# Gate products two by two between value products, logarithm and subtraction in two pieces

### What does this kernel compute?

```python
def first_block(x, p, ...):
    ...
        u = _rmsnorm(h, ln1_g[i])
        proj = u @ w_in[i]
        q, k, v, g, g_lr, cb, cc, cx = jnp.split(proj, offsets, axis=-1)

        gate_logits = (g_lr @ w_gate_up[i] + b_gate[i]).astype(jnp.float32)
        log_a = jax.nn.log_sigmoid(gate_logits) / GATE_NORMALIZER
        ...
        o = _gla_chunked(qh, kh, vh, ah).astype(x.dtype)
        ...
    return _rmsnorm(h, lnf_g)

def reference(...):
    x = first_block(x, p, ...)
    return second_block(x, ...)
```

### Which lines change?

The gate's products leave their place between `values(2)` and `values(3)`. A function `gates` puts two of them (four passes) behind each group of three value products of `values(2)`, from the second group on; the first waits for `glT`. The condition for the fifth place, that its bank was read, stays. Ln runs first over blocks 6 to 8, then over 0 to 5, and the subtraction likewise, each piece with a signal of its own; the products with `tri` and the first pair with `later` wait for the first piece only, those from the second pair on for the second. ScalarE rounds weight slot g3 after the logarithm and no more before the gate's values.

```diff
--- before.py
+++ after.py
@@ -344,8 +344,8 @@
         es_made, aroot, croot, cs_made, fin_root = stages("second_act", 1, 1, 1, 1, 1)
         nm_made, abag, vn_made, co_made, cbag, cn_made, fin_bag = stages("second_dve", 1, 1, 1, 1, 1, 1, 1)
         shift_made, = stages("stat_copied", 1)
-        z_abs, sp_made = stages("gate_logs", 5, 1)
-        z_min, la_made = stages("gate_mins", 5, 1)
+        z_abs, sp_made = stages("gate_logs", 5, 2)
+        z_min, la_made = stages("gate_mins", 5, 2)
         b_made, suf_made = stages("decay_sums", 1, 4)
         bT_made, dec_made = stages("decays_out", 1, 4)
         wk_hi, xp_hi_made = stages("rounded_first", 3, 16)
@@ -609,13 +609,15 @@
             for c in range(WB):
                 begin(f"v{c}")
 
-            def values(i):
+            def values(i, between=()):
                 wh, wl = weights_ready(f"v{i}")
                 for c in range(WB):
                     cs = slice(HALO + c * P, HALO + (c + 1) * P)
                     for kk in range(2):
                         k, ws = 2 * i + kk, slice(kk * 512, (kk + 1) * 512)
                         mm = three(bank(f"v{c}")[:, :], A_hi[:, k, cs], A_lo[:, k, cs], wh[:, ws], wl[:, ws], k == 0, k == KT - 1)
+                        if between:
+                            between[2 * c + kk]()
                     if i == 3:
                         mm.then_inc(acc_done, 1)
                 if i < 3:
@@ -634,17 +636,22 @@
                 dst = X[0][0:RANK + 1, (b - PB) * P:(b - PB + 1) * P] if b >= PB else X[1 + b // 4][0:RANK + 1, b % 4 * P:(b % 4 + 1) * P]
                 mm = pe.transpose(dst, lr_tok[:, b, :], ident[:, :])
             mm.then_inc(lrT_made, 1)
-            values(2)
-
-            pe.wait_ge(glT_made, 3)
-            for i, pair in enumerate(Z_PAIRS):
-                if i == 4:
-                    pe.wait_ge(*z_abs(1))
-                    pe.wait_ge(*z_min(1))
-                for e, b in enumerate(pair):
+            def gates(*which):
+                for i, e in which:
+                    b = Z_PAIRS[i][e]
+                    if i == 4:
+                        pe.wait_ge(*z_abs(1))
+                        pe.wait_ge(*z_min(1))
                     mm = pe.matmul(X[Z_BANK[i]][:, e * QK:(e + 1) * QK], glT[:, b, :], wgu[:, :], start=True, stop=True)
-                mm.then_inc(z_made, 1)
-
+                    if e == len(Z_PAIRS[i]) - 1:
+                        mm.then_inc(z_made, 1)
+
+            def first_gates():
+                pe.wait_ge(glT_made, 3)
+                gates((0, 0), (0, 1))
+
+            values(2, (lambda: None, first_gates, lambda: gates((1, 0), (1, 1)), lambda: gates((2, 0), (2, 1)),
+                       lambda: gates((3, 0), (3, 1)), lambda: gates((4, 0))))
             values(3)
             gemm("g2", A_hi, A_lo, win_cols)
 
@@ -655,6 +662,8 @@
                     mm = pe.matmul(X[j][:, c * P:(c + 1) * P], la[:, PB + c, j * P:(j + 1) * P], tri[:, :], start=True, stop=True)
             mm.then_inc(b_made.sem, 1)
             for n, pair in enumerate(SUF_PAIRS):
+                if n == 1:
+                    pe.wait_ge(*la_made(2))
                 if n == 2:
                     pe.wait_ge(*bT_made(1))
                 for e, b in enumerate(pair):
@@ -1086,7 +1095,7 @@
             act.activation(glT[:, PB:NB, :], X[0][0:RANK + 1, 0:W].rearrange("p (b n) -> p b n", b=WB), ACT.Copy).then_inc(glT_made, 1)
             act.activation(glT[:, 0:4, :], X[1][0:RANK + 1, :].rearrange("p (b n) -> p b n", b=4), ACT.Copy).then_inc(glT_made, 1)
             act.activation(glT[:, 4:6, :], X[2][0:RANK + 1, 0:2 * P].rearrange("p (b n) -> p b n", b=2), ACT.Copy).then_inc(glT_made, 1)
-            hi_until("v3"), hi_until("g2"), hi_until("g3")
+            hi_until("v3"), hi_until("g2")
 
             for i, pair in enumerate(Z_PAIRS):
                 act.wait_ge(z_made, i + 1)
@@ -1097,7 +1106,9 @@
             act.wait_ge(*z_abs(len(Z_PAIRS)))
             tick(act.activation(sp_flat, sp_flat, ACT.Exp, scale=-1.0))
             tick.wait()
-            act.activation(sp_flat, sp_flat, ACT.Ln, bias=col("one")).then_inc(sp_made.sem, 1)
+            for part in (sp[:, PB:NB, :], sp[:, 0:PB, :]):
+                act.activation(part, part, ACT.Ln, bias=col("one")).then_inc(sp_made.sem, 1)
+            hi_until("g3")
             act.wait_ge(fvec_out, 16)
             for c in range(WB):
                 copy_out(f"v{c}", V[:, c, :], bank(f"v{c}")[:, :], scale=rcol[:, PB + c:PB + c + 1])
@@ -1502,10 +1513,11 @@
                     ins = dve.tensor_scalar(la[:, b, :], X[Z_BANK[i]][:, e * QK:(e + 1) * QK], 0.0, None, ALU.min)
                 ins.then_inc(z_min.sem, 1)
             dve.wait_ge(*z_min(len(Z_PAIRS)))
-            dve.wait_ge(*sp_made(1))
-            dve.tensor_tensor(la[:, :, :], la[:, :, :], sp[:, :, :], ALU.subtract).then_inc(la_made.sem, 1)
-
-            dve.wait_ge(*la_made(1))
+            for i, blocks in enumerate((slice(PB, NB), slice(0, PB))):
+                dve.wait_ge(*sp_made(i + 1))
+                dve.tensor_tensor(la[:, blocks, :], la[:, blocks, :], sp[:, blocks, :], ALU.subtract).then_inc(la_made.sem, 1)
+
+            dve.wait_ge(*la_made(2))
             dve.tensor_copy(la_after[:, PB - 2, :], la[:, PB - 1, :]).then_inc(la_sums, 1)
             for i, b in enumerate(range(PB - 3, -1, -1)):
                 dve.wait_ge(la_sums, i + 1)
```

### What does the profiler show before the change?

The page is one execution under the profiler, slowest core; times in us unless marked ns, Lnnn a source line. Parts: engine busy times, 40 slices in busy tenths (PEclk is TensorE's granted clock), DMA queues, the critical chain, the costliest instruction groups (busy, mean ns, idle before and its releaser), DMA issues. The chain is left out here.

```text
span 639.8 us, 9308 instructions; the slowest of 8 cores (638.2 to 639.8 us)
## 1 busy us (share of the span) xinstructions
PE 626.6 (98%) x3648; PEld 593.0 (93%) x3648; DVE 318.6 (50%) x529; ACT 277.4 (43%) x458; POOL 229.6 (36%) x169
## 2 busy tenths in 40 slices
PE   7999999999999999999999999999999999999995
PEld 5999798999999999999999999999999999799952
DVE  5934254777675654333333333322222149859873
ACT  6745665353244544333333333333333455426750
POOL 0111407457216734344444433333343616431000
PEclk8999799999999999999999999999999999979999
DMA  8799201313122435333333443333344394199800
GB/s 241 245 275 322 73 1 56 111 44 121 34 67 67 132 133 189 128 112 124 125 111 127 132 133 131 121 124 123 127 133 132 98 283 143 21 232 329 288 1 33
DMA packets 26373, 86.68 MB, mean 135 GB/s; under 512 B 2977, under 2 KB 6578, under 8 KB 25946
## 3 DMA queue, kind: packets, MB, share of 16 engines
q1 hardware_dynamic: 26194, 85.83, 42.6%
q10 hardware_dynamic: 136, 0.26, 0.1%
HBM read 85.29 MB, written 0.79 MB: 135 GB/s over the span
## 5 line engine op out<-in xcount | busy, mean ns | idle before, releaser
L537 PE MATMUL acc_bank<-A_hi,w_hi 128*128 128x384 f32 (+1 forms) x536 | 182.9, 341 | 0.0
L538 PE MATMUL acc_bank<-A_lo,w_hi 128*128 128x384 f32 (+1 forms) x536 | 181.1, 338 | 0.0
L433 POOL TENSOR_TENSOR w_lo<-raw,w_hi 128x1024 fp32r<-128x1024 f32 x54 | 134.6, 2497 | 109.6 <-ACT w_hi L983 101.8
L983 ACT ACTIVATE w_hi<-raw 128x1024 fp32r<-128x1024 f32 x102 | 106.6, 1049 | 65.0 <-PE acc_bank L520 43.6
L433 DVE TENSOR_TENSOR w_lo<-raw,w_hi 128x1024 fp32r<-128x1024 f32 x48 | 63.8, 1329 | 87.1 <-ACT w_hi L983 87.1
L541 PE MATMUL acc_bank<-A_hi,w_lo 128*128 128x384 f32 (+1 forms) x536 | 104.9, 337 | 0.0
L537 PEld LDWEIGHTS acc_bank<-A_hi,w_hi 128*128 128x128 f32 x536 | 101.1, 189 | 1.1 <-issue 0.5
L538 PEld LDWEIGHTS acc_bank<-A_lo,w_hi 128*128 128x128 f32 x536 | 101.0, 188 | 0.6
L541 PEld LDWEIGHTS acc_bank<-A_hi,w_lo 128*128 128x128 f32 x536 | 94.9, 188 | 0.0
L1382 POOL TENSOR_TENSOR hid_lo<-bR,hid_hi 128x384 fp32r<-128x384 f32 x22 | 22.4, 1016 | 103.5 <-ACT hid_hi L1204 103.5
L518 PE MATMUL acc_bank<-hid_hi,w_hi 128*128 128x384 f32 x176 | 59.4, 338 | 0.0
(11 more groups left out here) (343 smaller groups left out, 1040.8 us busy)
## 6 DMA issues: line engine op xcount, KB each, us to landing
raw<-in_weights SPq DMA_DIRECT2D x134, 512.0 KB, 4.2
raw<-in_weights SPq DMA_DIRECT2D x8, 384.0 KB, 6.8
x_rows<-in_x_tok SPq DMA_DIRECT2D x2, 1536.0 KB, 15.5
wv<-in_weights SPq DMA_DIRECT2D x4, 512.0 KB, 18.2
h<-in_x_win SPq DMA_DIRECT2D x8, 193.0 KB, 6.2
row_t<-in_rows SPq DMA_DIRECT2D x1, 1540.0 KB, 15.6
bias<-bias_scratch SPq DMA_DIRECT2D x8, 192.0 KB, 7.3
out<-xr SPq DMA_DIRECT2D x2, 256.0 KB, 2.1
```

The costliest lines, as they stand in the source:

```text
L433: eng.tensor_tensor(w_lo[b][:, :], raw_of(name), f(w_hi[b][:, :]), ALU.subtract).then_inc(lo_made[b], 1)
L537: pe.matmul(dst, wh[:, ks], hi[:, k, cols], start=(i == 0), stop=False)
L538: pe.matmul(dst, wh[:, ks], lo[:, k, cols], start=False, stop=False)
L983: return act.activation(dst, src, ACT.Copy)
```

### How fast was the old version?

| | us |
|---|---|
| time, median of 3 runs (lowest, highest) | 642.25 (641.11, 642.58) |
| the profiled execution's own time | 641.55 |
| its span, slowest core (core 4) | 639.8 |
| spans of the other cores | 638.2 to 639.6 |
| TensorE matmul busy, core 4 | 626.6 (98%) |
| VectorE, ScalarE, GpSimd busy | 318.6, 277.4, 229.6 |

### What happened to the run time?

Change in run time: +0.74%.

The changed kernel takes 646.79 us (median of 4, 646.40 to 647.17) against 642.34 us for the kernel before (4 runs): ratio 1.0074, 95% interval 1.0063 to 1.0086, slower by 4.45 us. Some executions, of any kernel, are slower because cores of one half of the chip (0 to 3, or 4 to 7) run at a lower clock than the rest: their times are not compared, and cores 4 and 5, which ran so (at 0.81 or less) in two of the profiles further down, are left out. The profiled execution took 646.78 us; its slowest core spans 645.0 us.

The account below looks back on a forecast made before the run. TensorE was taken as the bound; regained clock and the vanished gap, less the glT wait, gave about 3.5 us or 2.0 us per core, 2.3 us in all: likeliest 639.9 us, range 638.6 to 641.9.

Parts of the forecast that it names:

- The block of gate products alone brings the clock down: Gate products of 17 rows, before the change: clock falls to 1.2 GHz, losing about 3.3 us on core 4, 1.7 on core 7.
- the clock stays at 2.4 GHz: TensorE, gate passes mixed with value products: clock expected to hold, winning back the 3.3 or 1.7 us lost.
- the gap ahead of the gates: TensorE, pause before the gate products: expected to vanish with the new order, gaining 0.3 us.
- Waiting for `glT`: TensorE, before the first gate products: expected to add about 0.15 us.
- Gain 3.5 us on a core of one kind, 2.0 us on one of the other: Expected gain per core: about 3.5 us on one like core 4, about 2.0 us on one like core 7.
- the 2.3 us in all: Whole kernel: both kinds of core end within 0.4 us, the second kind is slowest afterwards, so 2.3 us gained.
- The gate values come out 1.4 us earlier: Gate values ahead of logarithm and subtraction: about 1.4 us earlier; first subtraction piece ends near 81.5, TensorE wants it near 83.
- the chain behind: Logarithm, subtraction, copies of bT: expected to keep up; bT ends near 86.2, wanted at 86.4, at worst 0.3 us.
- The way to slower: Mixed stretch still counts as idle: clock falls earlier, stays low longer, bT comes late; 643.8 us, chance of slower 0.05.

### Why was the prediction wrong?

The prediction was 639.9 us (638.6 to 641.9), with 0.78 on faster; measured were 646.79 us against 642.34 us before, 4.45 us slower (ratio 1.0074). The main cause: the gate's products use 17 of the 128 rows, and a stretch in which they alternate with value products held TensorE's clock on only three of eight cores. On the other five the clock stayed at 1.2 GHz for 7 to 14 us, where it had been low for 3.4 or 6.8 us before, and the slowest core is the time. On the slowest core the stretch from `values(2)` (the third quarter of the value products) to g2 (the product behind the last quarter) grew by 4.57 us, from 15.89 to 20.46 us. At full clock the old order takes 12.70 us (read where the block was put back, on cores that kept the clock) and the spread order 14.25 us; so 1.55 us of the 4.57 are the four more trips between the two kinds of product, and 3.0 us are the longer low clock (20.46 - 14.25 = 6.2 us lost to it, against 15.89 - 12.70 = 3.2 us).

With the gate products put back in one block and the rest of the change kept, the time was that of before within a quarter of a per cent (ratio 1.0012, 1.0000 to 1.0024); with the spread alone, logarithm and subtraction in one piece, it was 1.0067 (1.0041 to 1.0092); with the spread and 128 rows, 111 of them zero, every core took 12.5 us at full clock and the ratio was 0.9966 (0.9948 to 0.9984, two executions). In the spread order the 128 rows also shorten the pauses at the switches, and the two effects on the clock were not separated there. In the one block the pauses are nearly the same with 17 and with 128 rows (4.15 and 4.05 us for its 18 passes), and the clock fell on 12 of 14 cores with 17 rows and on none of 16 with 128.

Point by point:

- *The block of gate products alone brings the clock down, 1.7 to 3.3 us lost per core.* Right: with 128 rows in the same block the fall is gone on all eight cores, and the stretch takes 12.32 us instead of 14.3 to 15.9. Against the 12.70 us at full clock the old order had lost 1.6 and 3.2 us.
- *With three value products between every four gate passes the clock stays at 2.4 GHz.* This is the step that failed. No row of the trace showed such a mixture; that value products in between would be enough was only assumed. It held on three cores of eight only. TensorE was occupied 6.00 of 6.00 us while the clock stood at 0.50, and the same order and columns with 128 rows held 2.4 GHz on every core. The Trainium skill, TensorE: Matmul & The Clock Gate, section "What's actually happening", says that the gate follows how busy the engine has been recently; the busy time of the profile does not bear that out here, as it was full in both cases and the clock was low only with the 17 rows. Once the clock was down the mixture itself took longer, 3.58 us a round instead of 1.95 us on the slowest core.
- *The columns stay the same, and the gap ahead of the gates goes.* The second term had the wrong sign. Ahead of the gate block the products start 0.32 us apart instead of 0.24 us, and the second value product behind it follows the first by 0.34 us instead of 0.23 us; both come back at every trip between products of 128 and of 17 rows. Five trips to the gate products and back instead of one cost 14.25 - 12.70 = 1.55 us on cores at full clock. So a core that had lost 1.6 us to the clock before won nothing on the stretch even where the clock now held (14.25 against 14.27 us). With 128 rows the five trips cost 12.52 - 12.32 = 0.2 us more than the one. In the trace the weight load starts 0.23 us ahead of its product where both products have 128 rows, and only with its product where one has 128 and the other 17, in either direction. The same page of the Trainium skill, section "Step-by-step: what each phase is for", says that the engine pulls a weight load ahead of running products when the row groups do not conflict, or when it goes to the background weights; the trace agrees for 128 rows, and which of the two conditions is missing at the switch no run here shows.
- *Waiting for `glT` adds about 0.15 us.* Nothing of it showed: the first gate pass starts 0.33 us behind the last value product, and 0.32 us at the later trips.
- *Gain 3.5 us on a core of one kind, 2.0 us on one of the other.* The second sum comes to 1.7 + 0.3 - 0.15 = 1.85 us; the 2.3 us in all go by that.
- *The gate values come out 1.4 us earlier, and the chain behind (logarithm, subtraction, copies of `bT`) follows, at worst 0.3 us of waiting.* The first half was wrong: on core 7 the last gate pass ended 10.0 us behind the first product of `values(2)`, at full clock, and 8.5 us behind it before, when the clock had not yet fallen. The pieces made up for it: on the cores at full clock TensorE waited 0.2 us, and without the pieces 1.6 us. The wait was not for `bT` but for the sums of `la`. Ahead of them stands a copy on VectorE that took 2.33 us instead of 0.29 us, at a time when GpSimd worked on slot g3, which the change had moved there; the prediction did not look at that. On the slowest core there was nothing to wait for.
- *The way to slower: the mixture counts as idle, 643.8 us.* The right mechanism, with 5 in 100 for slower at all, and too small: I took the low stretch for little longer than before, and counted no switches. It cost 4.45 us in place of 1.5.

### What carries over to other kernels?

Before small products are spread among large ones, look for a stretch of the trace where such a mixture already runs, and read its granted clock; a block that brings the clock down once can be cheaper than the same products thinly spread. Where the contraction is short, widening it with zero rows adds no column: here it brought the stretch from 14.3 to 15.9 us to 12.3 us in the block order, and from 14.3 to 20.5 us to 12.5 us in the spread order. When cores are independent and the slowest counts, a clock that holds on three cores of eight gains nothing. And when work is moved to another time, look at what the other engines do then: the rounding of slot g3, put behind the logarithm, brought GpSimd's part of it onto a copy of VectorE that stood in the way of TensorE.

### What did the runs show of the hardware?

- The granted clock fell to 0.50 with TensorE busy all the time, in or up to 1.1 us behind a stretch with products of 17 rows (23 of 30 cores in four profiles), and did not there with the same 256 columns on 128 rows (0 of 30 cores in four profiles).
- Between a product of 128 rows and one of 17 the weight load does not overlap the product before it: about 0.4 us for each trip there and back at full clock (1.94 us a round against 1.56 us). Whether the rows or the change of the tile's shape does it was not separated: behind the transposes, whose tile is 128*17, the second value product also starts 0.32 us after the first, with 128 rows for the gate too.
- The same program loses differently from core to core in one execution, and on other cores in the next. With the 17-row products in one block the stretch took 14.3 or 15.8 us in the kernel before, 12.7 or 15.8 us with the block put back on another chip; spread out, 14.25, 17.3, 18.9 or 20.5 us.
- With 128 rows in one block, a wait of 1.9 us on TensorE was followed by a low clock on four of eight cores (0.50 from 87 to 90 us on core 1); with the wait at 0.5 us, on none of eight. So such a wait may cost more than its own length; that the wait alone brought the clock down was not tested.
- A VectorE copy of 128x256 took 0.29 us alone and 2.3 us or more where a GpSimd operation of 2.9 us or longer ran at the same time, on every core of every profile; it ended 0.2 us behind that operation each time.
